# A hybrid decoder layer on one core: the expert stage's row gathers placed ahead of the scatters and issued one pair of tiles earlier

## The diff under test

In an even step GpSimd issues the gather before the scatter, as in the kernel before, but of the next pair but one, and waits for the turning of the next pair (`t+4` in place of `t+2`) ahead of it. The first two gathers are issued ahead of the loop, the second after the first has landed. The two semaphores of the buffers become one that counts all gathers, and TensorE waits for its count. At the end GpSimd waits for all gathers; their number is worked out by two more VectorE operations in the routing.

```diff
             then(V.tensor_copy(tiles_used[:, 0:1], end[0:1, NE-1:NE]))
             then(V.tensor_scalar(tiles_used[:, 1:2], end[0:1, NE-1:NE], -1.0, None, ALU.add))
+            then(V.tensor_reduce(nt[0:1, 0:1], ti[:].rearrange("p (t d) -> p t d", d=2)[:, :, 0], AX.X, ALU.add))
+            then(V.tensor_scalar(tiles_used[:, 2:3], nt[0:1, 0:1], 16.0, 32.0, ALU.mult, ALU.add))
...
-        x_loaded=[sem(f"x_loaded{j}") for j in range(2)]
+        x_loaded=sem("x_loaded")
...
                 pool.indirect_dma_start(out=xg[:, j], out_offset=None, in_=xn,
-                        in_offset=bass.IndirectOffsetOnAxis(ap=ic[:, j:j+1], axis=0)).then_inc(x_loaded[j], 16)
+                        in_offset=bass.IndirectOffsetOnAxis(ap=ic[:, j:j+1], axis=0)).then_inc(x_loaded, 16)
...
             gather(0, 0)
+            pool.wait_ge(x_loaded, 16)
+            gather(1, 1)
             pool.wait_ge(halves_ready, 1)
             def step(t, d, g):
                 if d%2==0:
-                    pool.wait_ge(x_turned_dve, t+2)
-                    gather(g*2+(d//2+1), (d//2+1)%2)
+                    pool.wait_ge(x_turned_dve, t+4)
+                    gather(g*2+(d//2+2), (d//2)%2)
                 if d: scatter_add(t-1)
             def last(used, final):
                 scatter_add(final)
+                pool.wait_ge(x_loaded, pool.value_load(tiles_used[0:1, 2:3], min_val=16*(S//TS+2),
+                        max_val=16*(MT//2+3)))
+                pool.sem_inc(pool_waited, 1)
                 pool.wait_ge(y_stored, used*16)
                 pool.sem_inc(pool_waited, 1)
...
             def turn_x(t, j, loads):
-                pe.wait_ge(x_loaded[j], loads)
+                pe.wait_ge(x_loaded, loads)
...
             def step(t, d, g):
                 if d==0: turn_x(0, 0, 16)
                 gate_up(t, (d//2)%2, d%2)
-                if d==0: turn_x(2, 1, 16)
-                elif d%2==0: turn_x(t+2, (d//2+1)%2, g*16+32)
+                if d%2==0: turn_x(t+2, (d//2+1)%2, g*32+(d//2*16+32))
                 if d: down(t-1)
                 turn_a(t)
...
-        tiles_used = sb("tiles_used", [1, 2], I32)
+        tiles_used = sb("tiles_used", [1, 3], I32)
```

## The computation

```python
def grouped_moe(h, router_w, router_b, w_gate_up, w_down):
    ...
    e_flat = e_idx.reshape(-1)
    tok = jnp.repeat(jnp.arange(T), TOP_K_EXPERTS)
    order = jnp.argsort(e_flat)
    tok_s = tok[order]
    gate_s = gates.reshape(-1)[order]
    group_sizes = jnp.bincount(e_flat, length=N_EXPERTS).astype(jnp.int32)
    xs = xt[tok_s]
    gu = lax.ragged_dot(xs, w_gate_up, group_sizes)
    gt, up = jnp.split(gu, 2, axis=-1)
    ys = lax.ragged_dot(jax.nn.silu(gt) * up, w_down, group_sizes) * gate_s[:, None].astype(xt.dtype)
    out = jnp.zeros_like(xt).at[tok_s].add(ys)
    return out.reshape(B, S, D)
```

## Baseline

| what | value |
|---|---|
| median of 3 runs | 6776.06 us (6760.39 to 6777.32) |
| profiled execution: own time / span | 6756.77 us / 6755.0 us |
| TensorE busy in the span | 6048.8 us (90%) |
| GpSimd busy in the span | 1079.3 us (16%) |
| expert stage, first and last turning of rows | 4755.0 and 6613.8 us |
| gathers of rows: count, time from issue to landing (min/median/max) | 42, 6.6/9.8/14.6 us |
| GpSimd waits for VectorE's result `y` (L1928 <- L2035) | 1602.2 us in 82 waits |

### Profiler output for the unedited kernel

How to read it: one execution, slowest core, us unless ns; L and a number is a source line. 1 busy time by engine, 2 the same in 40 slices (tenths; PEclk the granted TensorE clock), 3 DMA queues, 4 the chain that set the end, 5 groups by cost and what they waited for, 6 DMA issues and landing times. The chain is left out here.

```text
span 6755.0 us, 73739 instructions
## 1 busy us (share of the span) xinstructions
PE 6048.8 (90%) x23443; PEld 3011.4 (45%) x23443; DVE 2642.7 (39%) x4493; ACT 1192.5 (18%) x2702; POOL 1079.3 (16%) x1004
## 2 busy tenths in 40 slices
PE   7995898999999989899687999993899999999993
PEld 2553454544554456656564554551333333333331
DVE  0302888998999934334462111112111111111112
ACT  0402111112111023323352111110011011011012
POOL 0000000000000089888500000002011111101100
PEclk9996898999999999999889999996899999999996
DMA  6513232333232322222154111110876666788667
GB/s 244 172 58 108 77 104 68 113 111 105 76 112 91 104 90 87 90 82 85 51 168 182 75 68 68 62 68 28 294 244 247 208 235 227 281 303 295 240 229 292
DMA packets 310544, 987.31 MB, mean 146 GB/s; under 512 B 31016, under 2 KB 132686, under 8 KB 259422
## 3 DMA queue, kind: packets, MB, share of 16 engines
q1 hardware_dynamic: 267696, 822.78, 33.5%
q0 software_dynamic: 38512, 155.44, 8.2%
q10 hardware_dynamic: 4160, 6.91, 0.3%
HBM read 824.87 MB, written 160.19 MB: 146 GB/s over the span
## 5 line engine op out<-in xcount | busy, mean ns | idle before, releaser
L997 PE MATMUL idx_ps<-idx_w_in_ring,idx_hT_tiles 128*128 128x440 f32 x3584 | 1325.5, 532 | 0.0
L1970 PE MATMUL ex_ps<-ex_w_gate_up,ex_xT 128*64 128x512 f32 x5248 | 1148.6, 595 | 8.8 <-DMA ex_w_gate_up<-in_w_gate_up_dram 6.5
L997 PEld LDWEIGHTS idx_ps<-idx_w_in_ring,idx_hT_tiles 128*128 128x128 f32 x3584 | 679.9, 190 | 637.9 <-issue 637.9
L1544 PE MATMUL op_ps<-op_w_out,op_yT 128*128 128x512 f32 x2048 | 905.0, 598 | 8.6 <-issue 7.1
L1970 PEld LDWEIGHTS ex_ps<-ex_w_gate_up,ex_xT 128*64 128x64 f32 x5248 | 372.3, 137 | 725.8 <-issue 714.1
L1074 DVE MAX8 idx_max<-idx_isc 128x8 f32<-128x384 f32 (+13 forms) x448 | 639.8, 1428 | 67.6 <-DVE idx_isc L1066 4.4
L1077 DVE MATCH_REPLACE8 idx_isc<-idx_max,idx_isc 128x384 f32<-128x384 f32 (+13 forms) x448 | 631.8, 1410 | 2.1 <-issue 0.3
L1544 PEld LDWEIGHTS op_ps<-op_w_out,op_yT 128*128 128x128 f32 x2048 | 385.1, 192 | 459.9 <-issue 458.2
L1986 PE MATMUL ex_ps<-ex_w_down,ex_actT 128*64 128x512 f32 x2624 | 584.4, 598 | 3.2 <-issue 3.2
L2041 DVE TENSOR_TENSOR ex_gate_sig<-ex_ps,ex_sigmoid 128x256 f32<-128x256 f32 x82 | 34.8, 425 | 1081.9 <-ACT ex_sigmoid L2011 1081.9
L1185 POOL TENSOR_SCALAR att_ada_w_ring<-att_ada_w_ring,silu_c 128x512 f32<-128x512 f32 x256 | 398.2, 1564 | 40.2 <-DMA att_ada_w_ring<-in_ada_w_dram 35.9
(11 more groups left out here) (301 smaller groups left out, 5280.6 us busy)
## 6 DMA issues: line engine op xcount, KB each, us to landing
ex_w_gate_up<-in_w_gate_up_dram SPq DMA_DIRECT2D x256, 1024.0 KB, 14.7
ex_w_down<-in_w_down_dram SPq DMA_DIRECT2D x128, 1024.0 KB, 6.7
idx_hT_tiles<-h_tiles SPq DMA_DIRECT2D x114, 1024.0 KB, 5.2
att_ada_w_ring<-in_ada_w_dram POOLq DMA_DIRECT2D x128, 512.0 KB, 4.1
mod_ada_w_ring<-in_ada_w_dram SPq DMA_DIRECT2D x8, 4096.0 KB, 24.6
idx_w_in_ring<-in_w_in_dram SPq DMA_DIRECT2D x7, 3520.0 KB, 14.3
z<-idx_z_stage SPq DMA_DIRECT2D x112, 220.0 KB, 5.2
in_w_in_ring<-in_x_dram SPq DMA_DIRECT2D x16, 1024.0 KB, 7.8
```

The lines of the kernel that those rows point to most:

```text
L997: t=nc.tensor.matmul(ps[:, Z_BANK+j, 0:ZN2], hT[:, j, k], wz[:, cb%2, k], start=(k==0), stop=(k==KD-1))
L1544: m=nc.tensor.matmul(ps[:, n], yT[:, j, k], w[:, k, n*512:(n+1)*512], start=(k==0), stop=(k==KD-1))
L1970: m=nc.tensor.matmul(ps[g*64:(g+1)*64, GU].rearrange("p (u c) -> p u c", u=2), xT[:, j, k, h*64:(h+1)*64], w[:, :, g], start=(k==0), stop= ...
```

## A guess before measuring

The prediction took TensorE to be the limit in the expert stage, waiting only for gathered rows and weights. It summed 6776 - 57 + 4 = 6723 us, said 6720 because the profiled execution lies below the median, range 6698 to 6745.

## On the chip

The edit saved 0.78% of the run time.

| | before | after |
|---|---|---|
| median of 5 runs, us | 6760.39 (6751.20 to 6777.32) | 6709.82 (6705.95 to 6724.55) |
| ratio, 95% interval | | 0.9922 [0.9902, 0.9943] |
| span of the profiled execution, us | 6755.0 | 6709.6 |
| gather waits of TensorE, 4800 to 6640 us | 47.2 us in 18 | none |
| weight waits of TensorE in the stage | 6.5 us in 3 | 18.8 us in 22 |

The kernel became faster by 0.8%. (The median of before is now of five runs; it was 6776.06 us with three.)

A forecast was written before the change was run, and what follows sets the result against it.

The forecast's parts named there:

- TensorE bounds the stage: Expert stage: TensorE is the limit, busy 186.48 of 200 us in 6000 to 6200 us, waiting only for rows and weights.
- all 18 waits would go: Expert stage: TensorE's 18 waits for gathered rows, 47.2 us together, should all end.
- the gather should start some 44 us ahead of use: GpSimd's queue: a gather starts once the pair before is turned, two tiles (some 44 us) ahead of use and before the scatter.
- the full gain before any give-back is 47 to 59 us: Expert stage: excess of 65 us over 40 turning distances, less 6.5 us and a little for weights, gives 47 to 59 us.
- slower products after a pause: TensorE, expert stage: products right after a pause run slower; with the 47.2 us of waits they make up the gain.
- 4 us come back: Expert stage: the same bytes in less time turn some ended waits into weight waits, a few us; the sum adds 4.
- the added work is under 2 us: Two tiny VectorE operations, one more gather and a wait at the end cost under 2 us.
- scatters held back by the gather ahead of them: DMA queue: delayed scatter frees the output buffer late; 3 us in each of 41 pairs gives 6842 us; held unlikely.
- The last step from the sum: Whole kernel: 6723 was lowered to 6720 us because the profiled execution lies lower than the median.

## Review

### Why the forecast of 56 us less held, and where its terms were off

The main cause of the measured gain (0.9922 of the time before, 50.6 us between the medians) is that TensorE no longer waits for gathered rows. Before, a gather started about 5.3 us into the 14 us product at whose end its rows were due, 8.7 us ahead of that end, because it stood in GpSimd's queue behind a scatter that waited for its tile's result. In 5800 to 6200 us, where weights stream at over 300 GB/s, it landed 11.0 to 12.3 us after its issue; nine of the 18 waits, 26.5 of the 47.2 us, lie there. After the change the gather has passed that scatter and starts some 42 us ahead of its use (5898.39 and 5939.97 us for one pair), and the waits are gone. With the gather's place and moment put back, but the new counting semaphore, the wait at the end and the two VectorE operations kept, 44.6 us of the waits and the old time came back (ratio 0.9997).

- That TensorE bounds the stage, and that all 18 waits would go: right. None is left but the one at the head of the stage.
- That the gather should start some 44 us ahead of use: enough, but far more than needed. Issued behind the scatter of its own step, 29.8 us ahead, the kernel took 6707.89 us (0.9915). Put just in front of the scatter that it had stood behind, at nearly the old moment (11.3 us ahead in place of 8.7), it took 6711.20 us (0.9922). Each ended all the waits; the old gathers were late by 4.9 us at most. In both the gather has passed the scatter that it had stood behind, which waits for a result, and without that it can't start earlier, so the order and the distance weren't tried apart.
- That the full gain before any give-back is 47 to 59 us: the true size, 59.8 us (47.2 + 12.6), is a little over its top. The forecast took the excess from 40 distances between the turnings of one pair's rows and the next, less 40 undisturbed ones of 44.28 us, but the first holds one down product less and is 37.9 us. So the excess before was 71.5 us and not 65. The term that was too small is that of slower products after a pause and what else isn't a wait: at most 12 us were forecast, 17.8 us were there (the excess less 47.2 us of gather waits and 6.5 us of weight waits), and 12.6 us of them went. Of the 17.8, 11.0 us are the nine turnings that ran over 2 us, for example 3.68 in place of 1.97 us right after 3.58 us of standing still.
- That 4 us come back, mainly as waits for weights: too small, and in the dense stretch for another reason. Waits for weights grew by 12.3 us, from 6.5 to 18.8. The forecast gave the cause as the same bytes in less time. But with the gather issued behind the scatter of its step, some 13 us after the last of eight 1 MB weight transfers in place of 1 to 2 us, the dense stretch (5800 to 6200 us) ran at 325 to 336 GB/s without one wait, while the changed kernel had 313 to 329 GB/s and ten waits of 9.6 us in it. What comes back there is a collision in time: the new place of the gather is right behind the issue of those transfers, while they are under way. Elsewhere in the stage the changed kernel has 9.2 us of weight waits, the one with the gather behind the scatter of its step has 12.6 us, and the kernel before has 6.5 us; what makes those isn't shown beyond this, that with the gathers left out of the loop 0.8 us is left in all. The times of these two kernels don't differ measurably.
- That the terms come out near the measured gain is luck in part, for these two misses are of opposite sign. The forecast had 57 us gained and 4 given back, 53 us. In the stage: 47.2 us of gather waits and 12.6 us of the rest gained, 12.3 us of weight waits given back, 47.5 us net.
- That the added work is under 2 us: right. With the gather as before and the added work kept the ratio was 0.9997 [0.9987, 1.0008].
- That scatters held back by the gather ahead of them could make the kernel slower: it didn't happen. The median from a scatter's issue to its landing went from 8.4 to 9.1 us, with some 20 us from issue to the next write of its buffer, and TensorE has no wait for that buffer within the loop in either trace.

The forecast time, 6720 us, was 10 us above the measured 6709.8; it had started from a median of 6776 us, which five runs put at 6760.4, so most of the 10 us is the starting value. The last step from the sum, 6723, to 6720 us rested on no term of the kernel.

Left open: with the one scatter passed, a gather was issued 2.6 us sooner in its product and landed 1.9 us faster (9.5 in place of 11.4 us). Whether the faster landing comes from the scatter that is no longer ahead of it, or from its place 0.4 in place of 3.0 us behind the first of eight weight issues, wasn't tried apart. Nor was a kernel tried that moves only the weight transfers.

### What to carry to other kernels

When a transfer is late by a few microseconds, find out how late before changing its distance: here moving one issue in front of another that waited was worth as much as gathering a whole pair earlier. When its slack is ample, the place can be chosen for its neighbours: with the gather some 13 us behind the weight issues the waits in the dense stretch went, though the whole kernel's time didn't change measurably. And count a wait on TensorE at more than its length when products at the lower clock stand behind it, as they did behind seven of 18 waits here, and check that the distances that you call undisturbed all hold the same work.

### What the runs showed of the hardware that was not expected

- 1 MB of rows (128 of 8 KB), gathered in the dense stretch, took 11.4 us from issue to landing when issued 2.6 us behind a scatter and 3.0 us behind the first of eight weight issues, 9.5 us in front of the scatter and 0.4 us behind the first weight issue, 8.8 us when issued 1 to 2 us behind the last weight issue, and 7.6 us when issued 2.6 us behind a scatter but some 13 us behind the last weight issue (medians in 5800 to 6200 us).
- One gather of 1 MB in each pair of tiles, beside 12 MB of weights in the dense stretch, decides over waits of up to 1.5 us on the last weight pieces; the same bytes at another moment brought no wait there, at a DMA share of 0.91.
- A pause of 3.58 us of TensorE was followed by about 2.8 us of lost product time (1.7 us in the turning, 1.1 us in the next product), at a granted clock of 0.77 in a stretch of 15 us around it.
